# Candidate search and index decode moved from a stage after the query projection into it, and weight groups of the expert sum with them

**Profiler page.** The page is one execution under the profiler, slowest core; times in us unless marked ns, Lnnn a source line. Parts: engine busy times, 40 slices in busy tenths (PEclk is TensorE's granted clock), DMA queues, the critical chain, the costliest instruction groups (busy, mean ns, idle before and its releaser), DMA issues.

```text
span 3157.1 us, 27879 instructions
## 1 busy us (share of the span) xinstructions
PE 1909.8 (60%) x10194; PEld 1124.4 (36%) x10194; DVE 1708.7 (54%) x4042; ACT 371.3 (12%) x811; POOL 1454.0 (46%) x1540
## 2 busy tenths in 40 slices
PE   5989586677883231078787686677890000077787
PEld 3857465553652221033143365552660000011111
DVE  1622799852169999941105499852169888800000
ACT  2322221111111000010110121111110000000000
POOL 0000244335233666656655544335233666666664
PEclk8959697788996565589999797788995555599999
DMA  6557697558676999989999897548665999999998
GB/s 260 193 202 286 252 359 280 181 180 309 229 278 235 420 405 408 382 299 348 347 383 378 304 358 281 183 170 309 232 248 212 380 368 381 375 347 367 351 362 312
DMA packets 249064, 959.28 MB, mean 304 GB/s; under 512 B 32352, under 2 KB 33504, under 8 KB 231136
## 3 DMA queue, kind: packets, MB, share of 16 engines
q0 software_dynamic: 221184, 805.40, 68.4%
q1 hardware_dynamic: 19584, 142.62, 12.1%
q10 hardware_dynamic: 8160, 9.47, 0.9%
HBM read 955.02 MB, written 2.36 MB: 303 GB/s over the span
## 4 chain that ended last, share of the span: by engine, by line
PE 29%; DVE 23%; issue 21%; DMA 13%; POOL 11%; ACT 2%; another core or an unknown queue 1%; ACTq 0%; POOLq 0%; DVEq 0%
PE pb L545 19%; POOL sb_ring L522 11%; DMA sb_ring<-in_peer_v,sb_idxT 10%; DVE sb_ring L1882 9%; PE pv L545 9%; DMA sb_ring<-in_peer_u,sb_idxu 2%; PE pb L548 1%; DVE sb_big L1424 1%; DVE sb_pos L1766 1%; DVE sb_big L1553 1%; DVE sb_big L1836 1%; DVE sb_big L1832 1%; DVE sb_big L1840 1%; DVE sb_big L1572 1%
## 5 line engine op out<-in xcount | busy, mean ns | idle before, releaser
L522 POOL DMA_INDIRECT sb_ring<-in_peer_u,sb_idxu x768 | 727.6, 947 | 968.0 <-PE pv L545 387.4
L522 POOL DMA_INDIRECT sb_ring<-in_peer_v,sb_idxT x768 | 726.2, 946 | 715.3 <-PE pv L545 437.7
L1882 DVE CUSTOM_DVE_ANT_0 sb_ring<-sb_ring,pv 128x1024 f32<-128x1024 f32 x768 | 907.9, 1218 | 60.0 <-DMA sb_ring<-in_peer_u,sb_idxu 29.5
L545 PE MATMUL pv<-sb_ring,sb_wcol 128*32 128x512 f32 x3072 | 746.4, 644 | 172.4 <-DMA sb_ring<-in_peer_v,sb_idxT 144.3
L545 PE MATMUL pb<-sb_hT,sb_wring 128*128 128x256 f32 (+1 forms) x1888 | 372.4, 360 | 77.3 <-ACT sb_big L1038 30.9
L545 PEld LDWEIGHTS pv<-sb_ring,sb_wcol 128*32 128x32 f32 x3072 | 137.2, 114 | 727.8 <-DMA sb_ring<-in_peer_v,sb_idxT 524.9
L545 PEld LDWEIGHTS pb<-sb_hT,sb_wring 128*128 128x128 f32 x1888 | 327.1, 208 | 126.3 <-issue 61.5
L545 PE MATMUL pb<-sb_big 128*128 128x128 f32 (+2 forms) x1888 | 256.6, 307 | 62.5 <-DVE sb_big L1553 42.1
L548 PE MATMUL pb<-sb_cst,sb_dots 128*128 128x128 f32 x6 | 2.6, 426 | 456.6 <-issue 449.1
L545 PEld LDWEIGHTS pb<-sb_big 128*128 128x128 f32 (+1 forms) x1888 | 248.6, 217 | 79.3 <-DVE sb_big L1553 46.1
L1895 DVE COPY sb_accv<-pv 128x1024 f32<-128x1024 f32 x6 | 7.3, 1223 | 429.9 <-PE pv L545 429.9
(11 more groups left out here) (226 smaller groups left out, 1708.4 us busy)
## 6 DMA issues: line engine op xcount, KB each, us to landing
sb_wring<-in_w_in_blocks SPq DMA_DIRECT2D x32, 1024.0 KB
sb_ring<-in_w_mod_blocks SPq DMA_DIRECT2D x30, 1024.0 KB, 5.0
sb_wring<-in_w_q_blocks SPq DMA_DIRECT2D x27, 1024.0 KB
sb_wring<-in_w_mod_blocks SPq DMA_DIRECT2D x18, 1024.0 KB
sb_wring<-in_w_out_blocks SPq DMA_DIRECT2D x13, 1024.0 KB
sb_ring<-in_peer_u,sb_idxu POOLq DMA_INDIRECT x768
sb_ring<-in_peer_v,sb_idxT POOLq DMA_INDIRECT x768
sb_ring<-in_w_in_blocks SPq DMA_DIRECT2D x8, 1024.0 KB, 6.5
```

The source lines that it names most:

```text
L522: pool.indirect_dma_start(ring[:, j, :], None, a["tab_" + kind][l_of(q)], bass.IndirectOffsetOnAxis(ap=of, axis=0)).then_inc(rows_in[j], 16)
L545: return nc.tensor.matmul(out, lhsT, rhs, start=start, stop=stop)
L1882: dve.tensor_tensor_reduce(out=ring[:, j, :], in0=ring[:, j, :], in1=pv[:, :, :].rearrange("p a b -> p (a b)"), scale=1.0, scalar=0.0, op0 ...
```

**Old kernel.**

| | us |
|---|---|
| median of 3 runs | 3168.62 (3149.88 to 3177.56) |
| the profiled execution, its time | 3158.9 |
| its span | 3157.1 |
| unit 0, up to its modulation sums | 354 |
| unit 1, sample, 256 gathers of unit 0 beside it | 638 |
| unit 2, prompt, 512 gathers of unit 1 beside it | 789 |
| unit 3, sample, 256 gathers of unit 2 beside it | 635 |
| tail, 512 gathers of unit 3 | 741 |

**Computes.**

```python
q = (xt @ w_q).reshape(t, 8, 2, 128)                    # 8 heads, 2 halves
s = einsum('thpc,hpkc->thpk', q, sub_keys)              # 128 keys in each half
s_top, i_top = top_k(s, 16)
cand = s_top[:, :, 0, :, None] + s_top[:, :, 1, None, :]    # 16 x 16 per head
best, pos = top_k(cand, 16)
idx = take(i_top[..0..] * 128 + i_top[..1..], pos)      # 8 x 16 = 128 experts a token
gate = softmax(best)
act = gelu(sum_d(u_tab[idx] * x))                       # one u row per expert
out = sum_e(gate * act * v_tab[idx])                    # one v row per expert
```

**Patch.** The ten inner points of topk are gone. DVE now works on a quarter at a time inside `query`: behind the key search of quarter k it forms the candidates of those two heads for all tiles of the unit, finds their best 16 and decodes them (`quarter`), and collects the expert numbers in `idxrow`. Four calls replace one call a tile. `topk` keeps the copy of the numbers, their transpose and the gate. PE makes `scores(u, k)` half a weight block earlier, and the turn back to rows moves behind the last scores. The candidate tiles move into the tile `tok`, the compare scratch to the end of `big`. In the sample table seven groups leave scan, fnet, attp, att0 and att1, two leave topk, and nine join query; in the prompt table two move from query to topk. In unit 0 the weights of topk fall from 24 to 6, so the 40 blocks spread over the rest.

```diff
 SAMPLE_WEAVE = {
-    "scan": ([1, 0, 1, 0, 1, 0, 1, 0], 2), "fnet": ([], 2), "attp": ([1], 2), "att0": ([0, 1, 1], 1), "att1": ([1, 1, 1], 1),
-    "query": ([3] + [0, 0, 0, 1] * 4, 0), "topk0": ([1, 0, 1, 0, 1, 0, 1, 0, 0, 0], 0), "topk1": ([1, 0, 1, 0, 0, 0, 0, 0, 0, 0], 0)}
+    "scan": ([0, 0, 1, 0, 1, 0, 1, 0], 1), "fnet": ([], 1), "attp": ([1], 1), "att0": ([0, 1, 1], 0), "att1": ([0, 1, 1], 0),
+    "query": ([3] + [0, 1, 1, 1] * 4, 1), "topk0": ([3], 0), "topk1": ([1], 0)}
...
-    "query": ([2] + [0, 1, 0, 1, 1, 1, 1, 1] + [0, 1] * 3, 1), "topk0": ([0, 1, 0, 1, 0, 1], 7)}
+    "query": ([2] + [0, 1] * 8, 0), "topk0": ([12], 0)}
...
                         last.then_inc(*tick("q_full", (u, j)))
+                        if half == 0 and k and k % 2 == 0:
+                            scores(u, k // 2 - 1)
                         gap(u, "query", 1 + j)
                     release_block(b, "q_full", (u, j))
-                    if k and k % 2 == 0:
-                        scores(u, k // 2 - 1)
                 scores(u, 3)
+                for i in range(nt):
+                    for k in range(2):
+                        take([2 * i + k], ("h2_copied", (u, i, k)))
...
                     dve.wait_ge(*stepped())
+                    quarter(u, k)
+
+            def quarter(u, k):
...
+                for a0, a1, width, at in CELLS:
+                    rows = a1 - a0
+                    last = tt(cand[:, 0:nh, at:at + rows * width].rearrange("p h (a b) -> p h a b", b=width),
...
+                top16(lambda r: cand[:, r, :], nh, lambda r: best[:, k, r, :], lambda r: pos[:, 1, 16 * r:16 * r + 16])
...
+                last = stt(idxrow[:, 0:nt, 32 * k:32 * k + 32], two[:, 0], float(NKEYS), two[:, 1], ALU.mult, ALU.add)
+                last.then_inc(*(tick("idx_rows", u) if k == 3 else step()))
```

More of the change, by code:

```diff
@@ L183, in mix_points @@
     add("query", range(17), 2 * nt, 4)
-    add("topk0", range(10), 2, 4)
+    add("topk0", [0], 2, 4)
     return pts
@@ L949, in st_query @@
                 pe.wait_ge(*done("h_ready", (u, 1)))
-                for i in range(nt):
-                    for k in range(2):
-                        take([2 * i + k], ("h2_copied", (u, i, k)))
-                        for c in range(4):
-                            last = tr(pb[:, 2 * i + k, c * P:c * P + P], hT[:, 4 * k + c, i * P:i * P + P])
-                        last.then_inc(*tick("h2_full", (u, i, k)))
                 for k in range(8):
@@ L1018, in st_topk @@
                 q = seq_tiles(u)[i][0]
[L1019 to L1021 removed]
+                gap(u, f"topk{i}", 0)
+                pe.wait_ge(*done("idx_rows", u))
                 take([4], ("idxT_copied", q))
[L1023 removed]
+                tr(pb[:, 4, 0:P], idxrow[:, i, :]).then_inc(*tick("idxT_full", q))
             stages = {"load": st_load, "norm1": st_norm1, "proj": st_proj,
@@ L1301, in st_query, with rows_back @@
                 norm(u, 1)
-                for i in range(nt):
+                def rows_back(i):
                     t = GROUP_TILES[g][i]
@@ L1315, in st_query @@
                     fn(big_at(0, 16, NC)[:, j, :], pb[:, 4 + j % 2, 0:NC]).then_inc(*tick("q_copied", (u, j)))
+                    if j and j % 4 == 0:
+                        scores(j // 4 - 1)
                     gap(u, "query", 1 + j)
-                    if j >= 5 and j % 4 == 1:
-                        scores(j // 4 - 1)
                 scores(3)
+                for i in range(nt):
+                    rows_back(i)
             def st_topk(u, i):
-                gap(u, f"topk{i}", 8)
+                gap(u, f"topk{i}", 0)
                 act.wait_ge(*done("best_shifted", (u, i)))
@@ L1755, in st_out, with top16 @@
                         .then_inc(*tick("x_added", (u, j)))
-            def top16(rows, n, vals, idx, pause):
+            def top16(rows, n, vals, idx):
                 for lo in (0, 8):
@@ L1802, in st_topk @@
-                last.then_inc(*step())
-                dve.wait_ge(*stepped())
-                top16(lambda r: cand[:, r, :], 8, lambda r: best[:, r, :], lambda r: pos[:, 1, 16 * r:16 * r + 16],
-                      lambda: gap(u, f"topk{i}", next(points)))
-                ts(pos[:, 0, :], pos[:, 1, :], float(CELLS[1][3]), None, ALU.is_ge).then_inc(*step())
-                dve.wait_ge(*stepped())
-                for _, _, _, at in CELLS[2:]:
-                    stt(pos[:, 0, :], pos[:, 1, :], float(at), pos[:, 0, :], ALU.is_ge, ALU.add).then_inc(*step())
-                    dve.wait_ge(*stepped())
```

124 lines of the change are left out of this document (63 added, 61 removed).

**Forecast.** Unit 2 and the tail were taken as gather-bound, sample units as bound by their chain, PE waiting for v rows. 3158.9 - 70.4 - 7 + 3 = 3084.5 us profiled, 3094 on the median's scale; forecast the middle, 3088, range 3060 to 3135.

**Effect.** New time over old: 0.9728, so faster.

The changed kernel took 3082.95 us (median, 3073.91 to 3087.90), the kernel before 3167.34 us on the same chip (3149.88 to 3179.84): **ratio 0.9728, 95% interval 0.9705 to 0.9752**. Forecast was 3088, faster by over 1%. The profiled execution's span fell from 3157.1 to 3084.5 us, by 72.6; on that scale the forecast was a gain of 74.4. Between the medians the gain is larger, 84.4 us: the profiled execution of the kernel before lies 8.4 us under its median, that of the changed kernel 3.4 us above.

A forecast was written before the change was run, and what follows sets the result against it.

The forecast's parts named there:

- part 1: Sample units, scan to attention: seven v groups leave, so the output projection starts 33 us earlier in each unit.
- rule for v groups: On PE, a group ends 1.92 us after its turn, but not before 12.5 us after the group two ahead.
- walk: PE's list of unit 1 stepped through from scan to the output projection, giving 33 us earlier there.
- third rival: Moved groups buy nothing from scan to attention: the 33 us are missing, whole kernel 3151 us; chance 0.08.
- Part 2: Sample units' query stage with decode in the quarters: the v sum comes 35.2 us earlier, two units -70.4.
- Q = 25.5: One DVE quarter in the sample units' query stage: 24.0 us of pure work plus 1.5 us of stalls.
- rival of no stalls: DVE never stalls in the query stage, quarters of 24.0 us, whole kernel 3072 us; chance 0.15.
- rival of Q = 30: DVE stalls through the whole query stage, quarters of 30 us, whole kernel 3121 us; chance 0.17.
- Handover: Behind a sample unit's fourth quarter: copies, one PE transpose a tile, the gate and topk1's last group, about 4.5 us.
- part 3: Gather-bound unit 2: PE's 8.70 us wait for DVE in topk0 goes, 1.7 us paid back; -7 us.
- Part 4: Prompt unit 0: its quarters and gate take slightly longer with the decode moved; +3 us, between -1 and +6.
- Slower, by TensorE's clock in the query stage: PE, waiting for DVE in the query stage, drops to 1.2 GHz and sets the quarter: 3225 us; chance 0.03.

The follow-up runs named there:

- the doubled step: The changed kernel with one compare step of each half done twice in every sample-unit quarter: 0.9802 of the kernel before, the changed kernel beside it 0.9729.
- the groups alone: The kernel before with the changed sample table of v groups, topk's groups cut to three and one, decode left in topk: 0.9919 of the kernel before.

**Why the prediction held, point by point.**

- **Bound and chances.** The sample units' PE list was the place: they gave 70.5 of the 72.6 us, predicted 70.4. That equality is luck: unit 1 gave 4.4 us less and unit 3 4.5 more than forecast. In both, part 1 fell some 6 us short; in unit 3 the stretch behind the first key search gave 11.7 us, for 3.5, in part because it had been 2.6 us longer there before than in unit 1, from which the forecast was made.
- **Part 1, 33 us at the projection.** Measured 27.4 in unit 1 (42.4 + 77.5 to 35.1 + 57.4) and 26.7 in unit 3. The rule for v groups and the walk order were right: the long waits went, and 53.6 us for attention to projection is near what this list takes at 0.83 to 0.87 (50.6 to 52.7). The mis-sized term took 1.92 us and the old durations for every instruction, at the clock of the earlier trace rows, 0.90; measured were 0.85 and 0.91 to attention, 0.79 and 0.71 behind it. In unit 1 the walk can be redone with the measured rows. The products `sb_hT` took 5.84 us for 3.76, at a clock of 0.62 for 1.00, and the first group behind them 3.10 for 1.92, so that it ended 26.2 us behind scan's first row, walked as 22.4. By the walk's own rule of 12.5 us that carries over to the group ahead of the first scores, which ended at 737.01, 12.4 us behind the group two ahead of it and 3.1 us later than walked. The other 2.5 us lie between the first scores and the projection, where two groups took 3.64 us each. Unit 3 misses the same walk by 3.9 us from scan to attention and by 4.7 from there to the projection; that was not split further. The third rival, with all 33 us missing, falls.
- **Part 2, start of the first quarter.** Projection to first key search predicted 78.0, measured 77.0 and 77.5. PE waited 2.76 and 1.54 us for the rows of the third group, and the blocks began at 828.41, 49.7 us behind the projection's first product; the forecast had 49.5.
- **Part 2, Q = 25.5.** Pure work was taken as 24.0; the shortest quarters are 23.4, since key search (10.3 for 10.5), position steps (1.5 for 1.75), the six compare pairs (6.4 for 6.5) and the expert numbers (0.14 for 0.3) are each a little shorter. The means of a stage in three profiles of the changed kernel are 25.0, 23.9, 24.1, 23.9, 24.2 and 23.8. So the mis-sized term is the stall: under 1 us a quarter as a rule, not 1.5. On this point the rival of no stalls was nearer, and its time, 3072, was missed mainly because part 1 fell short by 12 us in the two units. The Trainium skill, Runtime: NRT & Kernel Launch, Instruction fetch mechanics, says that the cost of an engine's instruction refills is mostly hidden; five of six stages fit that (23.8 to 24.2), the fourth quarter of 27.7 us in the first profile doesn't, if its waits are refills, which no row shows. What the rows do show is that the stalls go with the list: in all six stages every wait of DVE over 0.3 us between the first key search and the transposes stands 91 to 105, 217, 327 to 339 or 414 to 437 recorded instructions behind the first key search. The quarter of 27.7 us lost 4.0 us at the last of these places, where the other two profiles lost 1.6 and 1.7 in unit 1. That DVE sets the quarter is shown by the doubled step. The rival of Q = 30 falls.
- **Handover.** 4.5 us predicted, 5.5 measured (955.79 to 961.27): topk1's group stands ahead of PE's second transpose, for which DVE waits 2.40 us. Moving it away leaves 1.7.
- **POOL's refill costs the gathers nothing, and part 2's end to part 3.** Unit 2 came out 3.0 shorter, at the bound, not 7. Its second v part fell from 224.0 to 214.6 us (217.2 and 219.3 in the other profiles of the changed kernel; 232.5 with the groups alone, where the decode is in topk), so the wait of 8.70 us did count. The part ahead of it grew from 566.2 to 572.6. Whether that is the ring that is no longer filled ahead of the handover, or the memory, was not separated.
- **Part 4.** +3 predicted, +5.0 measured, of which 3.6 lie between first key search and u operand and the rest ahead of it. It is also what the gate's end, 2.3 us later, and DVE's wait for the modulation sums behind it, 6.81 us for 4.06, add up to: two modulation blocks stood behind the transpose on PE, where one had stood before. The forecast walked DVE and not PE's list behind topk0. Putting them ahead removed 6.9.
- **Slower, by TensorE's clock in the query stage.** The clock was 1.00 in three quarters, PE 70 of 72 us busy. The clock did cost time, in the stage from which groups were taken, not in the one to which they went.
- **Tail.** Predicted unchanged; 4.0 us less in the first profile with the same code, and 749 to 750 us in the changed kernel's profiles on other chips. No cause was looked for.

**What to carry to other kernels.**

Two edits may save three times as much together as either does alone: work on one engine's list gains only when it lands under another engine's time, so look for the stage where DVE is long and move PE's row-bound work there, as far as one round of DVE covers (three groups here, not four). Check the stretch that the work leaves too, since an engine that idles there may come back slower (a group behind the softmax wait took 3.64 us for 1.92). And where several engines end a stage, read each one's list behind the last step that moves: both small losses here (2.4 us of topk1, 6.8 of unit 0) were items left on PE's list between the transposes of the expert numbers or behind them.
